# Residual norms with their factors as diagonal matrices in the transposes

### Which function is being tuned?

```python
def rms_norm(x, g):
    return x * rsqrt(mean(x * x, axis=-1) + EPS) * g

h = rms_norm(x, ln1_g)                       # 1: to w_in
x = x + concat(attn(h), delta(h)) @ w_out
h = rms_norm(x, ln2_g)                       # 2: to the router and the experts
x = x + experts(h)
h = rms_norm(x, norm_mix_g)                  # 3: to w_in_2
x = x + merged_branches(h) @ w_out_2
h = rms_norm(x, norm_mlp_g)                  # 4: to the MLP
x = x + square(relu(h @ w_up)) @ w_down
return rms_norm(x, norm_final_g)             # 5
```

### What was edited?

- The sums of squares of norms 2, 4 and 5 are taken in halves of 512 columns on ScalarE inside the preceding product's stage, as the residual's halves are summed; the last two of eight pieces follow in the norm's stage, one on ScalarE and one on VectorE. For norm 3 the whole tiles are squared in the combine's stage.
- For norms 1 to 4, x is no longer scaled into a copy: the transpose becomes a product of a block of x with a diagonal matrix of the factors. Root, diagonals, products and splits are one stage (`turn_normalised`).
- For norm 1 the loads have a semaphore for each tile; squares follow each tile's landing, and loading, norm, transposes and the first two weight splits (now last) are one stage.
- For norm 5 the factor and the final gain are applied in one operation, and the gain is loaded during the MLP.
- The experts' stage takes x and the factor where it read the scaled copy.

```diff
+    def squares_between(stat, sq):
+        def act_also(act, st, j, left):
+            if j == 2:
+                act.wait_ge(evac["dve"], left)
+                for tt in range(TT):
+                    square_of_x(stat, sq, tt, 0)
+                act.wait_ge(evac["dve"], left + 1)
+                for tt in range(2):
+                    square_of_x(stat, sq, tt, 1)
+        return act_also
...
+    def inverse_root(tag, stat):
+        s_var, s_std = local(f"{tag}_var"), local(f"{tag}_std")
+        ss, inv = stat[:, 0, :], stat[:, 2, :]
+        def by_act(act):
+            act.wait_ge(s_var, 1)
+            nc.scalar.activation(inv, ss, ACT.Sqrt).then_inc(s_std, 1)
+        def by_dve(dve, st):
+            nc.vector.tensor_scalar(ss, ss, 1.0 / D, EPS, ALU.mult, ALU.add).then_inc(s_var, 1)
+            dve.wait_ge(s_std, 1)
+            st.then(nc.vector.reciprocal(inv, inv))
+        return by_act, by_dve
+    def turn_normalised(tag, gain, stat, by, act_squares=None, dve_squares=None, n_act=0):
...
+        def act_part(act, st):
+            if act_squares:
+                act_squares(act, s_sq)
+            root_act(act)
+            for c in range(KT):
+                act.wait_ge(s_t, c + 1)
+                nc.scalar.activation(act_hi[:, c, :], PS[:, c, :], ACT.Copy, scale=col(gain, c)).then_inc(s_h, 1)
+        def dve_part(dve, st):
...
+            root_dve(dve, st)
+            for tt in range(TT):
+                V.tensor_scalar(by[:, tt, :], ident, stat[:, 2, tt:tt + 1], None, ALU.mult).then_inc(s_dg, 1)
+            for c in range(KT):
+                dve.wait_ge(s_h, c + 1)
+                V.scalar_tensor_tensor(act_lo[:, c, :], PS[:, c, :], col(gain, c), act_hi[:, c, :].bitcast(F32), ALU.mult, ALU.subtract)
+        def pe_part(pe):
+            pe.wait_ge(s_dg, TT)
+            for c in range(KT):
+                for tt in range(TT):
+                    last = nc.tensor.matmul(PS[:, c, tt * P:(tt + 1) * P], x[:, tt, c * P:(c + 1) * P], by[:, tt, :], start=True, stop=True)
+                last.then_inc(s_t, 1)
+        add_stage(pe=pe_part, act=act_part, dve=dve_part)
...
-    normalise("n1", x[:, :, :], xn[:, :, :], stat_a[:, 0:TT], stat_b[:, 0:TT], D, sq_b[:, :])
-    transposes("t1", lambda tt, c: xn[:, tt, c * P:(c + 1) * P], lambda c: col("ln1", c))
+    with together():
+        add_stage(sp=first_sp)
+        turn_normalised("n1", "ln1", stat_1, turn_1, first_act, first_dve, 2)
+        add_stage(act=first_splits_act, dve=first_splits_dve)
...
-    normalise("n2", x[:, :, :], xn2[:, :, :], stat_m[:, 0, :], stat_m[:, 1, :], D, sq_m[:, :])
...
-        transposes("t2", lambda tt, c: xn2[:, tt, c * P:(c + 1) * P], lambda c: col("ln2", c))
+        turn_normalised("n2", "ln2", stat_m, turn_m, *last_squares(stat_m, sq_m))
...
-    hidden("h2a", "mix2", lambda: load_small("g2", w_gates2, g2w))
+    with together():
+        load_small("g2", w_gates2, g2w)
+        turn_normalised("h2", "mix2", stat3, turn3)
...
-    hidden("h3", "mlp2")
+    turn_normalised("h3", "mlp2", stat3, turn3, *last_squares(stat3, sq3))
...
-    normalise("nf", x[:, :, :], xn3[:, :, :], stat3[:, 0, :], stat3[:, 1, :], D, sq3[:, :])
-    add_stage(pool=lambda pool, st: pool.dma_start(gfin[:, :], gfin_in).then_inc(s_gf, 16))
...
+                nc.vector.scalar_tensor_tensor(xn3[:, tt, :], x[:, tt, :], stat3[:, 2, tt:tt + 1], gfin[:, :], ALU.mult, ALU.mult).then_inc(s_fin, 1)
```

More of the change, by code:

```diff
@@ L472, in normalise, with square_of_x @@
         add_stage(act=act_part, dve=dve_part)
+    def square_of_x(stat, sq, tt, half):
+        s = slice(half * 512, half * 512 + 512)
+        return nc.scalar.activation(sq[:, tt, s], x[:, tt, s], ACT.Square, accum_out=stat[:, half, tt:tt + 1])
+    def squares_between(stat, sq):
[8 more added lines that the diff above has]
+        return act_also
@@ new lines, in last_squares, with by_act, dve_joins @@
+    def last_squares(stat, sq):
+        def by_act(act, s_sq):
+            square_of_x(stat, sq, 2, 1).then_inc(s_sq, 1)
+        def by_dve(dve, st):
+            s = slice(512, 1024)
+            st(nc.vector.tensor_tensor_reduce(out=sq[:, 3, s], in0=x[:, 3, s], in1=x[:, 3, s], scale=1.0, scalar=0.0,
+                                              op0=ALU.mult, op1=ALU.add, accum_out=stat[:, 1, 3:4]))
+            dve_joins(st, stat)
+        return by_act, by_dve, 1
+    def dve_joins(st, stat):
+        st.wait()
+        st.then(nc.vector.tensor_tensor(stat[:, 0, 0:2], stat[:, 0, 0:2], stat[:, 1, 0:2], ALU.add))
@@ new lines, in turn_normalised @@
+    def turn_normalised(tag, gain, stat, by, act_squares=None, dve_squares=None, n_act=0):
+        s_sq, s_dg, s_t, s_h = (local(f"{tag}_{n}") for n in ("sq", "dg", "t", "h"))
+        root_act, root_dve = inverse_root(tag, stat)
+        def act_part(act, st):
[6 more added lines that the diff above has]
+        def dve_part(dve, st):
+            V = nc.vector
+            if dve_squares:
+                dve_squares(dve, st)
+            if n_act:
+                dve.wait_ge(s_sq, n_act)
+            if n_act == 1:
+                st.then(V.tensor_tensor(stat[:, 0, 2:4], stat[:, 0, 2:4], stat[:, 1, 2:4], ALU.add))
+            root_dve(dve, st)
[11 more added lines that the diff above has]
+        add_stage(pe=pe_part, act=act_part, dve=dve_part)
@@ L476, in build @@
     xv = x_in.rearrange("o (t p) d -> p (o t) d", p=P)
     attn_bias = at("attn_bias", o_w + 8 * KB, [P, HA, BIAS_AT[-1]])
-    xn = at("xn", o_b, [P, TT, D])
     token_u = at("token_u", o_w + 40 * KB + 512, [P, TT], U32)
     sq_b = at("sq_b", o_m, [P, TT * D])
-    stat_a = at("stat_a", o_w, [P, 32])
-    stat_b = at("stat_b", o_w + 128, [P, 32])
+    stat_1 = at("stat_1", o_w, [P, 3, TT])
+    turn_1 = at("turn_1", o_w + KB, [P, TT, P])
+    s_x = [sem(f"x_in{tt}") for tt in range(TT)]
     def first_sp(sp):
@@ L485, in first_sp @@
         for tt in range(TT):
-            sp.dma_start(x[:, tt, :], xv[:, tt, :]).then_inc(s_load, 16)
+            sp.dma_start(x[:, tt, :], xv[:, tt, :]).then_inc(s_x[tt], 16)
         sp.dma_start(consts[:, :, :], consts_in).then_inc(s_load, 16)
@@ L491, in build, with first_act, first_dve, first_splits_act @@
     s_bias = sem("s_bias")
-    def first_pool(pool, st):
-        pool.wait_ge(s_load, 7 * 16)
     def load_bias(pool, st):
         pool.dma_start(attn_bias[:, :, :], bias_in).then_inc(s_bias, 16)
-    def first_act(act, st):
-        act.wait_ge(s_load, 7 * 16)
+    def first_act(act, s_sq):
+        for tt in range(2):
+            act.wait_ge(s_x[tt], 16)
+            nc.scalar.activation(sq_b[:, tt * D:(tt + 1) * D], x[:, tt, :], ACT.Square, accum_out=stat_1[:, 0, tt:tt + 1]).then_inc(s_sq, 1)
+        act.wait_ge(s_load, 3 * 16)
+    def first_dve(dve, st):
+        for tt in range(2, TT):
+            dve.wait_ge(s_x[tt], 16)
+            st(nc.vector.tensor_tensor_reduce(out=sq_b[:, tt * D:(tt + 1) * D], in0=x[:, tt, :], in1=x[:, tt, :], scale=1.0, scalar=0.0,
+                                              op0=ALU.mult, op1=ALU.add, accum_out=stat_1[:, 0, tt:tt + 1]))
+        dve.wait_ge(s_load, 3 * 16)
+        st.wait()
+    def first_splits_act(act, st):
         for u in range(SPLIT):
             split_hi(act, u, u, 1)
-    def first_dve(dve, st):
-        dve.wait_ge(s_load, 7 * 16)
+    def first_splits_dve(dve, st):
         for u in range(SPLIT):
@@ L508, in first_dve @@
         nc.vector.tensor_copy(token_u[:, :], cols[:, COLS["token"]:COLS["token"] + TT])
-    add_stage(sp=first_sp, act=first_act, dve=first_dve, pe=lambda pe: pe.wait_ge(s_load, 7 * 16), pool=first_pool)
-    normalise("n1", x[:, :, :], xn[:, :, :], stat_a[:, 0:TT], stat_b[:, 0:TT], D, sq_b[:, :])
-    transposes("t1", lambda tt, c: xn[:, tt, c * P:(c + 1) * P], lambda c: col("ln1", c))
+    with together():
+        add_stage(sp=first_sp)
+        turn_normalised("n1", "ln1", stat_1, turn_1, first_act, first_dve, 2)
+        add_stage(act=first_splits_act, dve=first_splits_dve)
     q_tok = at("q_tok", o_b, [P, TT, 512])
@@ L1375, in residual_out @@
         return nc.vector.tensor_tensor(x[:, ms, s], x[:, ms, s], ps, ALU.add)
-    dense("wout", halves(w_out, 0, 4), "token", residual_out, "dve", mix_hi, mix_lo, lent=(SPLIT, delta_stage))
-    xn2 = at("xn2", o_w, [P, TT, D])
-    sq_m = at("sq_m", o_b, [P, TT * D])
+    sq_m = at("sq_m", o_b + 16 * KB, [P, TT, D])
     o_r = o_w + 36 * KB
-    stat_m = at("stat_m", o_r, [P, 2, TT])
-    normalise("n2", x[:, :, :], xn2[:, :, :], stat_m[:, 0, :], stat_m[:, 1, :], D, sq_m[:, :])
+    stat_m = at("stat_m", o_r, [P, 3, TT])
+    turn_m = at("turn_m", o_w, [P, TT, P])
+    dense("wout", halves(w_out, 0, 4), "token", residual_out, "dve", mix_hi, mix_lo, lent=(SPLIT, delta_stage), act_also=squares_between(stat_m, sq_m))
     NR = NG + NE
@@ L1532, in act_part @@
             for tt in range(TT):
-                nc.scalar.activation(tok_hi[:, tt, :], xn2[:, tt, :], ACT.Copy).then_inc(s_h, 1)
```

(64 more changed lines are left out.)

### Where does the old version spend its time?

The page is one execution under the profiler, slowest core; times in us unless marked ns, Lnnn a source line. Parts: engine busy times, 40 slices in busy tenths (PEclk is TensorE's granted clock), DMA queues, the critical chain, the costliest instruction groups (busy, mean ns, idle before and its releaser), DMA issues.

```text
span 2727.9 us, 34386 instructions
## 1 busy us (share of the span) xinstructions
PE 2426.9 (89%) x13152; PEld 2084.3 (76%) x13152; DVE 1409.8 (52%) x1600; ACT 1115.7 (41%) x1357; POOL 357.4 (13%) x193
## 2 busy tenths in 40 slices
PE   5898599874899999997599789999998998899996
PEld 4667498764899999996488678888886887688885
DVE  2345567534699999997321532263223434433433
ACT  2344555321677777775223221222224641323221
POOL 0100111001464555543000000000000000000000
PEclk9899799986999999998799999999998989899998
DMA  5201000120699999998232023322331002133221
GB/s 202 93 16 47 1 1 1 62 66 0 220 379 381 378 378 380 381 380 300 101 108 78 1 93 95 106 93 93 99 102 62 1 1 77 62 108 93 92 93 39
DMA packets 145194, 359.01 MB, mean 132 GB/s; under 512 B 6621, under 2 KB 82525, under 8 KB 128449
## 3 DMA queue, kind: packets, MB, share of 16 engines
q1 hardware_dynamic: 142736, 346.64, 35.6%
q0 software_dynamic: 2352, 10.89, 1.1%
HBM read 337.57 MB, written 19.93 MB: 131 GB/s over the span
## 4 chain that ended last, share of the span: by engine, by line
PE 82%; DVE 7%; issue 4%; ACT 3%; DMA 1%; DVEq 1%; ACTq 0%; POOLq 0%; POOL 0%; SPq 0%; PEldq 0%
PE PS L332 22%; PE PS L1722 12%; PE PS L349 9%; PE PS L1708 7%; PE PS L2484 6%; PE PS L2499 6%; PE PS L1092 4%; PE PS L2345 2%; PE PS L2328 1%; PE PS L2355 1%; PE PS L405 1%; PE PS L1566 1%; ACT whi L249 1%; DVEq L2578 1%; DVE wlo L256 1%
## 5 line engine op out<-in xcount | busy, mean ns | idle before, releaser
L256 DVE TENSOR_TENSOR wlo<-raw,whi 128x2048 fp32r<-128x2048 f32 x246 | 602.8, 2451 | 644.4 <-ACT whi L249 644.3
L249 ACT ACTIVATE whi<-raw 128x2048 fp32r<-128x2048 f32 x246 | 470.4, 1913 | 530.9 <-PE PS L332 181.0
L332 PE MATMUL PS<-act_hi,whi 128*128 128x512 f32 x704 | 274.4, 390 | 2.8 <-DVEq L2578 2.0
L332 PE MATMUL PS<-act_lo,whi 128*128 128x512 f32 x704 | 273.9, 389 | 0.0
L332 PE MATMUL PS<-act_hi,wlo 128*128 128x512 f32 x704 | 273.9, 389 | 0.0
L1686 POOL TENSOR_TENSOR st_lo<-sorted_h,st_hi 128x512 fp32r<-128x512 f32 x64 | 191.9, 2999 | 11.6 <-POOL st_hi L1683 11.6
L256 DVE TENSOR_TENSOR wlo_x<-raw,whi_x 128x2048 fp32r<-128x2048 f32 x64 | 145.7, 2276 | 36.5 <-ACT whi_x L249 36.2
L1722 PE MATMUL PS<-whi,st_hi 128*128 128x256 f32 x520 | 153.1, 294 | 6.9 <-POOL st_lo L1686 6.9
L349 PE MATMUL PS<-whi,act_hi 128*128 128x512 f32 x384 | 151.0, 393 | 9.2 <-DVEq L2578 9.2
L332 PEld LDWEIGHTS PS<-act_hi,whi 128*128 128x128 f32 x704 | 132.1, 188 | 30.9 <-ACTq L2578 3.0
L332 PEld LDWEIGHTS PS<-act_hi,wlo 128*128 128x128 f32 x704 | 132.1, 188 | 27.4
(11 more groups left out here) (537 smaller groups left out, 5288.9 us busy)
## 6 DMA issues: line engine op xcount, KB each, us to landing
raw<-in_w_up SPq DMA_DIRECT2D x80, 1024.0 KB, 5.1
raw<-in_w_down SPq DMA_DIRECT2D x80, 1024.0 KB, 5.1
raw<-in_w_in SPq DMA_DIRECT2D x66, 1024.0 KB, 5.2
raw<-in_w_gate SPq DMA_DIRECT2D x64, 1024.0 KB, 5.3
y_sorted<-y_sb SPq DMA_DIRECT2D x64, 256.0 KB, 4.3
raw<-in_w_out SPq DMA_DIRECT2D x8, 1024.0 KB, 5.1
raw<-in_w_ml SPq DMA_DIRECT2D x4, 1024.0 KB, 5.0
raw<-in_w_sc SPq DMA_DIRECT2D x4, 1024.0 KB, 5.0
```

The source lines that it names most:

```text
L249: nc.scalar.activation(parts(u, wide)[0], raw[:, raw_slot(u), :], ACT.Copy).then_inc(hi_ready, 1)
L256: nc.vector.tensor_tensor(lo, raw[:, raw_slot(u), :], hi.bitcast(F32), ALU.subtract).then_inc(lo_ready, 1)
L332: last = nc.tensor.matmul(ps[:, m, :], a, b, start=(c == 0 and k == 0), stop=(c == KT - 1 and k == 2))
```

### How long did it take before?

| what | value |
|---|---|
| time, median of three runs | 2734.49 us (2734.41 to 2740.91) |
| the profiled execution's own time | 2729.66 us |
| its span | 2727.9 us |
| busy: TensorE, VectorE, ScalarE | 89%, 52%, 41% |
| first weight unit (w_in) landed | 13.0 us |
| after the combine: last sum begins, squares begin, first transpose | 1312.67, 1314.09, 1320.91 us |
| MLP: last sum begins | 2706.68 us |
| load of the final gain is issued | 2714.79 us |

### Faster or slower?

Change in run time: -0.73%.

| | before | after |
|---|---|---|
| time, median (range) of four runs | 2734.45 us (2734.11 to 2740.91) | 2715.16 us (2714.3 to 2719.25) |
| the profiled execution's own time | 2729.66 us | 2715.51 us |
| its span | 2727.9 us | 2713.7 us |

The ratio is 0.9927, 95% interval 0.9909 to 0.9945: faster by 19.3 us in the medians. The two profiled executions are 14.2 us apart; the one of before was nearly 5 us quicker than its kernel's median.

What follows compares the result with a forecast made beforehand. The prediction took TensorE, busy for 89% of the span, to bound the kernel; savings of 3.4, 3.4, 3.1, about 8.2 and 9 us at five idle places were summed to 27 us, giving 2707 us, likely between 2698 and 2717.

Steps and rivals of the forecast that it cites:

- the sum of 27 us: Whole kernel: the savings at the five changed places together, 27 us, giving a forecast of 2707 us.
- the last norm: End of the kernel: early gain load, merged product and scaling, and shorter squares save about 8.2 us.
- the one on the diagonal products: Norms 1 to 4: 64 diagonal products took 9.7 us, 326 ns each, against 5.92 us for 32 transposes; no difference counted.
- its case of a slower kernel: Diagonal products in a cold array take three times a transpose's 0.21 us: 128 cost 54 us more, 2762 us; chance 0.02.
- Earlier starts: Shorter squares and scaling save about 3.4 us before the MLP, 3.4 ahead of the router, 3.1 after the combine.
- At the start: First stage: norm starts as x lands, splits go behind the transposes, stage ends at about 27 instead of 35.84: 9 us saved.
- The clock's few us: TensorE's clock: an earlier rise after shorter pauses could add a few us of gain.

### Why was the prediction right in direction and too large?

The forecast was 2707 us, within 2698 to 2717, faster; measured were 2715.16 us. Direction and range held, the sum of 27 us did not: the medians are 19.3 us apart, the two profiled executions 14.2. That the range held was in part luck: the 14.2 us of the traces, taken off the median of before, would have given 2720 us.

**The main cause of the gain** is the last norm: nothing runs beside it, so what is cut from it comes off the end. From the last product to the end the trace shows 21.2 us before and 12.2 after. Put into the kernel before by itself, the new last norm took the time from 2733.5 to 2726.1 us and this tail to 11.6 us. Forecast were 8.2 us. The changed first stage by itself gave 3.7 us (2729.8 us). The rest of the traces' 14.2 us is small: 1.0 us around norm 3, whose stretch scatters by more than that (37.2 to 39.1 us with the norm of before), and stretches of unchanged code in which TensorE's granted clock differed (1.6 us won at the start of the MLP, 2.1 in the three branches, 1.8 lost ahead of the delta rule).

**The step that failed** is the one on the diagonal products: 64 of them in 9.7 us were read from the rows of before, no difference to the transposes was counted. The 64 were records, not products. The program issues 32 there; the trace has two records for a float32 product, and one for a transpose. At the same granted clock a record takes the same time in both: about 0.21 us at 0.50 and 0.11 us at 1.00. So a product costs two transposes, not none more as the forecast's sum had it, nor three as in its case of a slower kernel; the 54 us of that case did not come, since the factor is two and most of the products ran at 1.00. In the four changed places the products took 9.3, 10.0, 9.6 and 8.7 us, where the transposes took 5.7, 6.3, 6.0 and 5.9: 13.7 us more, about the 12.8 us between the forecast and the difference of the traces (7.7 us between the forecast and the medians); smaller terms of both signs stand beside it. With plain transposes at norms 3 and 4 alone (the factor left out, all else equal) TensorE started just as early, and the two stretches from the product ahead to the product behind were 3.4 and 2.5 us shorter; 1.6 us came back as a slower start of the MLP and 2.1 us in the branches, and the time, 2715.6 us, did not move. With the scaled copy and the transposes put back everywhere, the four stretches were 5.7 us shorter, though the scaling takes 2.74 us against 0.87 for the diagonals; the time was 2714.0 us, 1.2 us less, which is within the noise.

On this price, the Trainium skill ("FP8 and Floating Point Precision", section "TensorE Precision Notes") says that true FP32 takes four passes through the array. The traces here show two records for each product, and its time agrees with four passes: at a granted clock of 1.00 a product of 128 columns took 0.22 us, as long as a product of rounded operands over 512 columns (192 of them in 43.8 us, 0.23 us each). The page would have put a warning behind the row.

**The other steps.** Earlier starts: before the MLP the way from the norm's start to TensorE's start fell from 6.8 to 3.5 us (3.4 us forecast, 3.3 measured); ahead of the router from 6.15 to 2.95 us (3.4 forecast, 3.2 measured); after the combine, from the last sum's start, from 8.2 to 5.6 us (3.1 forecast, 2.6 measured). These were right, and the second records took nearly all of them: the stretch with the router's norm ended 0.4 us longer than before. At the start 9 us were forecast, the first weight product at 27; it came at 30.2, 5.7 us earlier than before. The second records took 3.6 us there (9.3 against 5.7), which is all of the 3.2 us that were missed. Then 2.1 us more went back, since the first weight products ran at the low rate (granted clock 0.50 from 30.2 to 34.6, where it was 1.00 before), which the forecast did not see. With the splits put first (2714.2 us) the pause ahead of them was 2.2 us instead of 7.3, and they still started at the low rate; in the kernel before they started at the full rate behind a pause of 2.3 us. So the length of the pause alone does not decide; what does, stays open. The clock's few us that the forecast allowed for showed at the MLP, whose first 192 products took 43.8 us instead of 45.3. But this was no earlier rise: before, the granted clock had risen to 1.00 over the transposes and fell back to 0.50 for the first 3 us of the MLP; after, it stayed at 1.00. The branches won 2.1 us by a higher granted clock too.

**What stays open.** The 5 us between the medians' difference and the traces' were not found. They lie in the profiled execution of before (2729.66 us, at the fast end of its kernel's 2729.0 to 2740.9 us). One stretch is wide enough to hold them: the experts', where no kernel differs in what it streams, took 638.3 to 644.3 us in eight profiled executions, in no order that follows the change. No timed run has its stretches recorded, so this is argued, not shown. The 2 us that unchanged stretches lost ahead of the delta rule and the 2 us that they gained in the branches are differences of TensorE's granted clock, with the rows in the last section; why the clock took another level there, some 200 to 300 us behind the nearest changed norm, is open. The gain in the branches goes with the diagonal products at norm 3 in all eight traces; the loss ahead of the delta rule does not go with those at norm 1.

### What carries over to other kernels?

Count the instructions that the program issues against the records of the trace before taking a price from a row: here 64 records were 32 float32 products, and the mistake was worth half the forecast. Folding a scale into a transpose saves the scaling on VectorE but turns one record of TensorE into two of the same length; here, where TensorE is the next in the chain, the copy was the shorter way by 5.7 us over the four places, clearly so (3.1 us) ahead of the router, and the total did not show it. A norm at the very end has nothing to hide behind: taking its sums early, loading its gain early and merging its last two passes brought, by the traces, more than all the rest of the change.

### What did the runs show of the hardware?

- At the same granted clock a diagonal product costs two transposes. Rows of norm 4, kernel before (transposes), cut where the granted clock rises (window, its length, PE busy with its records, ..., PEclk):

```profile
core 0: us, PE busy (x) PEld busy (x) DVE busy (x) ACT busy (x) POOL busy (x), PEclk, DMA share, GB/s
2348.55:2353.10 4.55, 4.54 (x22) 4.55 (x23) 2.30 (x4) 2.75 (x5) 0.00 (x0) 0.50 0.00 2
2353.10:2354.47 1.37, 1.37 (x12) 1.14 (x10) 1.27 (x2) 1.37 (x3) 0.00 (x0) 0.98 0.00 0
```

and kernel after (diagonal products):

```profile
2342.70:2345.50 2.80, 2.80 (x13) 2.80 (x14) 0.00 (x0) 0.69 (x1) 0.00 (x0) 0.50 0.29 111
2345.50:2351.40 5.90, 5.90 (x53) 5.72 (x52) 4.62 (x7) 4.12 (x6) 0.00 (x0) 1.00 0.00 0
```

  A record takes 0.21 to 0.22 us at 0.50 (the level of 1.2 GHz) and 0.11 us at 1.00 (2.4 GHz), in both kernels. The clock rose over the transposes as well as over the products. The Trainium skill ("TensorE: Matmul & The Clock Gate", section "Part 4: PE-mode transpose") says that the transpose mode does not count as TensorE activity in the same way; these rows do not show it, since nothing but transposes ran on TensorE from 2348.55, after 11.2 us of idle time, and the clock stood at 0.98 from 2353.10. What followed differed: behind the transposes of the kernel before and behind plain transposes of x at norm 4 the MLP's first 192 products took 45.3 and 45.4 us, behind transposes with the scaled copy put back 43.8 us, as behind diagonal products. Which of the two comes is open.
- The granted clock differed far behind the changed norms, where the code is the same; that the change is the reason is not shown. Of the kernel before, keys transposed ahead of the delta rule (first row) and products in the branches (second):

```profile
312.10:313.90 1.80, 1.80 (x18) 1.72 (x16) 0.00 (x0) 1.74 (x5) 0.00 (x0) 1.00 0.00 0
1537.20:1540.90 3.70, 3.70 (x11) 2.92 (x10) 0.40 (x1) 0.51 (x2) 0.00 (x0) 0.54 0.00 0
```

and the same work in the kernel after:

```profile
309.60:312.10 2.50, 2.50 (x18) 2.46 (x16) 0.00 (x0) 1.86 (x5) 0.00 (x0) 0.69 0.00 0
1534.40:1536.50 2.10, 2.10 (x11) 1.82 (x11) 0.42 (x1) 0.51 (x2) 0.00 (x0) 1.00 0.04 8
```

  With 48 transposes some 20 us ahead of those keys (8.1 us at 0.63 instead of 6.5 at 0.79) these make up the 1.8 us lost ahead of the delta rule and most of the 2.1 us won in the branches.
- The stretch in which 64 experts' weights stream, at 339 to 342 GB/s, differs by up to 6 us from execution to execution, more than most single parts of this change are worth. Other stretches that kernels share repeat less evenly than one trace tells: to within 0.6 us ahead of the delta rule and in the branches, but in two groups about 2 us apart (the branches: 257.7 to 258.1 and 260.1 to 260.5 us), the stretch with w_out and norm 2 to within 0.2 us, but that with norm 3 to within 1.9 us only (37.2 to 39.1 us in the three kernels whose norm 3 is that of before).
